# Twelve more expert rows added by VectorE, and two search steps placed one turn later

### What does this kernel compute?

```python
q = (xc @ wq).reshape(c, PEER_HEADS, 2, PEER_QDIM // 2)
sc = jnp.einsum('thpd,hpkd->thpk', q, keys)
top_v, top_i = lax.top_k(sc, PEER_TOPK)
cand = (top_v[:, :, 0, :, None] + top_v[:, :, 1, None, :]).reshape(c, PEER_HEADS, -1)
...
best_v, best_pos = lax.top_k(cand, PEER_TOPK)
ids = jnp.take_along_axis(cand_id, best_pos, axis=-1)
gate = jax.nn.softmax(best_v, axis=-1)
ug = u_tab[ids]
act = jax.nn.gelu(jnp.einsum('td,thkd->thk', xc, ug)) * gate
vg = v_tab[ids]
return jnp.einsum('thk,thkd->td', act.astype(vg.dtype), vg)
```

### What was edited?

VectorE also adds the fourth slot of turns 5, 13, 15 and 16 in each of the first three passes, twelve slots in all, which TensorE and the diagonals of ScalarE then leave out. In the last pass "pairs 1" comes in turn 1 instead of 0 and "ids 1" in turn 3 instead of 2; the other steps keep their turns.

```diff
-ADD_FIRST, ADD_LAST = 20, 30
+ADDED = (5, 13, 15, 16, *range(20, 31))
...
-    spread = [["pairs 1"], [], ["ids 1"], [], ["pairs 2"], [], [], ["ids 2"], [], [], ["pairs 3"], [], [], ["ids 3"]]
+    spread = [[], ["pairs 1"], [], ["ids 1"], ["pairs 2"], [], [], ["ids 2"], [], [], ["pairs 3"], [], [], ["ids 3"]]
...
         def added(m):
 
-            return m // HALVES < PASSES - 1 and ADD_FIRST <= m % HALVES <= ADD_LAST
+            return m // HALVES < PASSES - 1 and m % HALVES in ADDED
```

### What did one profiled run look like?

The page is one execution under the profiler, slowest core; times in us unless marked ns, Lnnn a source line. Parts: engine busy times, 40 slices in busy tenths (PEclk is TensorE's granted clock), DMA queues, the critical chain, the costliest instruction groups (busy, mean ns, idle before and its releaser), DMA issues.

```text
span 1572.2 us, 15089 instructions
## 1 busy us (share of the span) xinstructions
PE 1375.0 (87%) x4622; PEld 747.1 (48%) x4622; DVE 1155.2 (73%) x2745; ACT 454.9 (29%) x1096; POOL 605.7 (39%) x525
## 2 busy tenths in 40 slices
PE   8899999999696997988888699999879787877877
PEld 4668445654473443544365245555437433333333
DVE  6929989787688886874668887886658987665555
ACT  3523244343211233342122134343112222121112
POOL 1003345444243334553434334544443443333332
PEclk9989999999798998998999899999989899899899
DMA  9548999999999999999999999999999999999998
GB/s 355 224 147 343 422 421 421 405 417 421 423 402 422 422 402 405 422 420 422 421 418 419 420 415 417 421 394 383 421 423 421 410 406 421 421 422 420 423 420 341
DMA packets 89820, 627.87 MB, mean 399 GB/s; under 512 B 10081, under 2 KB 11361, under 8 KB 20750
## 3 DMA queue, kind: packets, MB, share of 16 engines
q0 software_dynamic: 74144, 537.97, 83.0%
q1 hardware_dynamic: 15598, 88.95, 14.0%
HBM read 625.82 MB, written 1.06 MB: 399 GB/s over the span
## 4 chain that ended last, share of the span: by engine, by line
PE 45%; DMA 30%; DVE 15%; issue 6%; ACT 3%; POOL 1%; SPq 0%; DVEq 0%; ACTq 0%
DMA ring<-table_uv,ids 29%; PE ps L1765 25%; DVE ring L1360 6%; PE ps L1729 5%; PE ps L1529 3%; PE ps L1480 2%; PE ps L1696 2%; PE ps L1519 1%; ACT diag L868 1%; ACT acts L843 1%; PE ps L1596 1%; POOL ring L1829 1%; PE ps L1781 1%; PE ps L1606 1%; DVE weights L1369 1%
## 5 line engine op out<-in xcount | busy, mean ns | idle before, releaser
L1765 PE MATMUL ps<-ring,diag 128*128 128x512 f32 x1884 | 893.8, 630 | 173.7 <-ACT diag L868 169.9
L1829 POOL DMA_INDIRECT ring<-table_uv,ids x512 | 600.0, 1172 | 931.9 <-PE ps L1765 776.9
L1765 PEld LDWEIGHTS ps<-ring,diag 128*128 128x128 f32 x1884 | 372.0, 202 | 644.8 <-issue 636.1
L1360 DVE CUSTOM_DVE_ANT_0 ring<-ring,h 128x1024 f32<-128x1024 f32 x384 | 456.0, 1223 | 150.9 <-DMA ring<-table_uv,ids 148.0
L843 ACT ACTIVATE acts<-dots,small 128x4 f32<-128x4 f32 x126 | 37.5, 297 | 883.0 <-DVE dots L1360 856.6
L1360 DVE CUSTOM_DVE_ANT_0 ring<-ring,ps 128x1024 f32<-128x1024 f32 x120 | 144.6, 1220 | 98.9 <-DMA ring<-table_uv,ids 98.6
L868 ACT ACTIVATE diag<-cst,weights 128x128 f32<-128x128 f32 x471 | 151.4, 390 | 29.1 <-DVE weights L1369 28.9
L1729 PEld LDWEIGHTS ps<-hT,W 128*128 128x128 f32 x896 | 101.9, 192 | 3.5 <-issue 2.9
L1729 PE MATMUL ps<-hT,W 128*128 128x128 f32 x896 | 103.0, 275 | 0.2 <-ACT hT L710 0.2
L1529 PE MATMUL ps<-W,hT 128*128 128x512 f32 (+2 forms) x160 | 60.1, 529 | 1.3 <-DVE hT L991 1.3
L1696 PE MATMUL ps<-W,hT 128*128 128x512 f32 x128 | 57.3, 593 | 0.8 <-DVE hT L1205 0.8
(11 more groups left out here) (322 smaller groups left out, 1217.4 us busy)
## 6 DMA issues: line engine op xcount, KB each, us to landing
W<-peer_wq SPq DMA_DIRECT2D x9, 2048.0 KB, 13.0
W<-w_out SPq DMA_DIRECT2D x6, 2048.0 KB, 13.2
W<-w_in SPq DMA_DIRECT2D x8, 1282.0 KB, 10.9
ring<-table_uv,ids POOLq DMA_INDIRECT x512, 13.1
W<-w_in SPq DMA_DIRECT2D x8, 898.0 KB, 10.5
W<-peer_wq SPq DMA_DIRECT2D x12, 512.0 KB, 12.9
W<-w_in SPq DMA_DIRECT2D x8, 768.0 KB, 9.4
W<-w_in SPq DMA_DIRECT2D x8, 514.0 KB, 12.1
```

What stands on the lines that cost most here:

```text
L1360: v.tensor_tensor_reduce(ring_u[:, r, :], ring_u[:, r, :], tokens, 1.0, 0.0, ALU.mult, ALU.add, dots[:, s:s + 1]).then_inc(dots_done, 1)
L1765: mm = pe.matmul(ps[:, c, :], diag[:, s, :], ring_v[:, r, c * 512:(c + 1) * 512], start=(k == 0), stop=(k == SLOTS - 1), skip_group_check= ...
L1829: gp.indirect_dma_start(ring[:, place(t), :], None, table_uv, bass.IndirectOffsetOnAxis(ap=ids[:, b, k:k + 1], axis=0)).then_inc(pair_in[p ...
```

### How long did it take before?

| | |
|---|---|
| median of 3 runs | 1573.01 us (1569.9 to 1574.76) |
| the profiled execution, its own time | 1573.96 us |
| its span | 1572.2 us |
| PE, DVE, ACT, POOL busy | 1375.0, 1155.2, 454.9, 605.7 us |
| chain that ended last | PE 45%, DMA 30%, DVE 15%, issue 6%, ACT 3% |
| bytes read and rate | 625.82 MB, 399 GB/s over the span |

### What was predicted before the run?

The prediction took the gathers' DMA transfers to bound most of the span, at a share of 1.01. Gains of about 4.4 us less some 0.4 for VectorE made 4 us, giving 1569.0 us, range 1564.5 to 1574.5.

### Did it help?

The kernel needs nearly the same time, 0.37% more.

The changed kernel takes 1578.35 us (median of 6 runs, 1575.39 to 1582.04), the kernel before 1572.9 us (6 runs, 1569.9 to 1574.76). The ratio is 1.0037 with a 95% interval of 1.0020 to 1.0054: slower by 5.45 us.

A forecast was written before the change was run, and what follows sets the result against it.

The forecast's parts named there:

- Only what fills a hole of the DMA counts: Whole kernel: four slots a pass save TensorE 7.5 us, but only time filling stretches of lowered DMA share shortens the run.
- The list of places where the DMA share falls: Shares of 0.80 at 580 to 590 us, 0.91 at 1060 to 1070, 0.96 at 1250 to 1260; 0.99 from 500 and 1000.
- the row at 1060 us: Third pass, 1060 to 1070 us: DMA share 0.91, 1.0 us to win there, some 2 us with its neighbours.
- the term of the first pass: First pass, the four added slots: half a microsecond of gain.
- The sum: All gains together about 4.4 us, less some 0.4 for VectorE's additions where it is full: 4 us.
- The term of the second pass: Second pass, turn 5, ahead of the 580 us hole with 2.1 us in it: one slot gives back about 1.7.
- The third pass: Turns 13, 15 and 16, about the hole around 1060 us: about 1.7 us comes back, VectorE taking over part of the wait.
- The moved search steps: Last pass: a 5.1 us step moves behind the next dots; perhaps 0.5 us of a 0.5 to 0.7 us hole returns.
- The strongest way to a slower kernel: Where VectorE is 95% busy, its 1.285 us delays dots, diagonals, TensorE: new holes of 6 us, 1579 us; slower: chance 0.07.

### Why was the prediction wrong?

The forecast was a gain of 4 us, to 1569.0, in a range up to 1574.5; measured were 5.45 us of loss, 1578.35. The main cause is TensorE's clock in the first pass. With one slot fewer in turn 5, and VectorE 1.285 us later, TensorE waited 4.94 us for the diagonals of turn 6, not 1.62; its granted clock fell from 1.00 to 0.50, and the four slots took 10.15 us instead of 7.10. The same happened in turns 14, 17 and 19 (9.70, 10.12 and 8.80 us). From turn 4 to turn 24 the first pass grew from 222.0 to 230.6 us; a second profile of the same first pass, with the later passes as before, had 227.4. From turn 4 to turn 10 the changed first pass took 68.8 and 68.2 us in these two profiles; three profiles of the unchanged one had 64.7 to 65.3, and two in which TensorE had matmuls of zeros and kept its clock at turn 6 had 66.0 and 66.6. With the added slots in the first pass alone the kernel was 4.2 us slower than before (ratio 1.0023, 1.0008 to 1.0037); with TensorE kept busy by matmuls of zeros where it had waited, and VectorE's work that of the changed kernel, the ratio was 1.0005 (0.9988 to 1.0023), an interval that just touches that of the whole change (1.0020 to 1.0054).

Point by point:

- "Only what fills a hole of the DMA counts" (a hole is a stretch in which the transfers run below their full rate) was right as a measure: the first pass lost by new holes, 271 GB/s at 300 to 310 us and 329 at 340 to 350, where before had 385 and 420. Two readings under it were loose. The list of places where the DMA share falls left out the stretch from 100 us, with a share of 0.84. And the row at 1060 us has 1.0 us in it by its share, but 1.9 by its bytes.
- That less work for TensorE can at worst be worth nothing was the step that failed. It was taken for granted in the term of the first pass, put at 0.5 us of gain with no row for it, and measured as a loss of 8.6 us in one profile and 5.4 in another. The sum had the duration of a slot (1.87 us) and no clock in it, though TensorE already waited 1.62 us ahead of turn 6 before the change, and the 1.72 us taken away (7.03 us for four slots, 5.31 for three) could, with VectorE's 1.285 us, only make that wait longer. The three add up to 4.6 us, and 4.94 were measured.
- The term of the second pass held in its direction. Turn 5 was to give 1.7 us back at the hole of 580 us. By bytes, the two windows from 580 us lacked 2.1 + 1.3 = 3.5 us before and 0.9 + 0.6 = 1.5 after, a gain of 2.0. The whole pass took 378.2 to 379.4 us in five profiles with the added slots and 379.5 to 380.7 in three without, about 1 us less.
- The third pass was forecast to win 1.7 us from turns 13, 15 and 16, and lost about 2: it took 366.9 to 368.7 us in three profiles without the added slots and 369.0 to 370.6 in five with them. The hole around 1060 us did shrink against the profile of before, from 6.0 us in its five rows to 3.5, but it was partly a feature of that one profile: in a run whose work there is the same as before's it was 4.3. And turn 5 of this pass, on which the forecast had nothing, opened a new hole, 359 and 364 GB/s from 980 to 1000 us where before had 421 and 419, and sent the clock down once more at turn 6 (4.26 us of wait, 8.80 us of additions). The clock is not all of it there: the pass was as long, 369.0 and 369.6 us, in the two profiles in which matmuls of zeros kept the clock at that turn.
- The moved search steps, forecast at 0.5 us of gain, had no measurable effect alone: ratio 1.0008 (0.9992 to 1.0024).
- The strongest way to a slower kernel was named as VectorE's 1.285 us, which delays dots, diagonals and TensorE, with 1579 us. Its size was near, but by luck, as the clock was not in it. With VectorE's additions kept and TensorE given back the same columns in zeros, turns 4 to 24 of the first pass took 222.9 us, 0.9 more than before, which is within the 2.5 us that three profiles of the unchanged first pass differ by; with TensorE relieved and VectorE's additions cut to 0.285 us, they took 225.9, 3.9 more. Both together cost 5.4 and 8.6 us in two profiles of the same work, so whether they do more together than one by one is not shown. Both lengthen the same wait at turn 6: 3.04 us with VectorE's part alone, 4.35 with TensorE's and the short additions, 4.48 and 4.94 with both.

What stays open: with the first pass put back the kernel was still 2.9 us slower than before (1.0029, 1.0013 to 1.0045), although its profile has no more than before's between turn 4 of the first pass and turn 29 of the last (1356.4 against 1356.5 us). Part of that is the choice of the execution: the profiled one took 1572.73 us, 3.3 below the median of its kernel, and that of before 1573.96, 0.9 above the median on the same chip. Some 2 us lost in the third pass and 1 won in the second would account for about 1 us. The rest was not tied to a line. With TensorE's columns kept in zeros the kernel took 1576.27 us though its first pass lost only 0.9 us; in its profile, 1.9 of the 2.6 us by which the span is longer than before's lie ahead of turn 4, which says nothing of the median. The mechanism at turn 6 is shown by profiles that repeat to 0.6 us, and two of the times point the same way; the split of the 5.45 us over the passes is not known to better than some 3 us.

### What carries over to other kernels?

Before you take work from TensorE, look at how it stands between two waits: if it already waits ahead of a burst of matmuls, the relief lengthens that wait, and a fall of the granted clock can cost more (3 us a turn here) than the work that was removed (1.7 us). Relieve it only where it is busy without a break, as in turn 5 of the second pass, and set each place by its own profile: the same four turns lost 5 to 9 us in the first pass and won about 1 in the second. Take a hole in one profile for a forecast only if a second profile of the same work has it too.

### What did the runs show of the hardware?

The clock does not follow the length of a wait alone: behind 3.04 us of waiting four slots took 7.10 us, at full rate, behind 2.55 us in another place 10.15 us, where short matmuls of 128x32 had come ahead of the wait. What came ahead does not settle it either: at turn 14 of the same first pass, behind the same matmuls and the same wait of 3.28 us, the four slots took 9.70 us in one profile and 7.10 in another. Matmuls of zeros kept the clock up too: behind 3.60 us of them the additions took 7.11 us.

A large part of the scatter between profiles has its origin in the first 110 us, where the kernels are alike. Windows from 60 to 110 us, first of before, then of after, of the kernel with the columns kept in zeros, and of that with the search steps moved:

```profile
60.00:110.00 50.00, 44.82 (x193) 31.91 (x191) 22.47 (x48) 17.45 (x42) 0.00 (x0) 0.83 0.25 84
```

```profile
60.00:110.00 50.00, 43.96 (x226) 30.48 (x226) 23.99 (x57) 20.55 (x46) 0.48 (x1) 0.97 0.32 118
```

```profile
60.00:110.00 50.00, 45.14 (x179) 31.34 (x177) 19.75 (x42) 16.64 (x37) 0.00 (x0) 0.76 0.21 75
```

```profile
60.00:110.00 50.00, 44.15 (x226) 30.81 (x227) 23.97 (x60) 20.05 (x46) 1.02 (x1) 0.97 0.31 117
```

The mean granted clock is 0.83, 0.97, 0.76 and 0.97, and TensorE got through 193, 226, 179 and 226 records. They reached turn 4 at 191.6, 185.2, 193.6 and 184.4 us, and in all eight profiles a lower clock there goes with a later turn 4. So one profile can seem faster or slower by 9 us before the change has acted at all; to compare two traces, start at the first instruction that the change can reach.
